# Input projection on one core: two token groups share each weight tile, in two PSUM banks by turns

## The edit

In `group(g)` the loop over the four token groups becomes a loop over two pairs. Inside a pair each weight tile (a slice `k` and a part) is multiplied with the two token groups one after the other, so that consecutive matmuls write two banks by turns. Both banks are awaited ahead of the pair, and each gets its `out_ready` from its own last matmul; `w_used` is signalled in the last pair. Nothing else in the kernel differs.

```diff
             def group(g):
                 for m in range(TG):
-                    for t in range(BANKS):
-                        pe.wait_ge(evacuated[t], TG * g + (m + 1))
-                        first, final = (m, t) == (0, 0), (m, t) == (TG - 1, BANKS - 1)
+                    for pair in range(BANKS // 2):
+                        ts = (2 * pair, 2 * pair + 1)
+                        for t in ts:
+                            pe.wait_ge(evacuated[t], TG * g + (m + 1))
+                        first, final = (m, pair) == (0, 0), (m, pair) == (TG - 1, BANKS // 2 - 1)
                         for k in range(KT):
                             if first:
                                 pe.wait_ge(w_lo_done, KT * g + (k + 1))
                             for n, (w_part, u_part) in enumerate(PARTS):
                                 w, u = (w_hi, w_lo)[w_part], (uT_hi, uT_lo)[u_part]
-                                mm = pe.matmul(po[t][:], w[:, k, m * P:(m + 1) * P],
-                                               u[:, k, t * GROUP:(t + 1) * GROUP],
-                                               start=(k == 0 and n == 0), stop=(k == KT - 1 and n == 2))
+                                for t in ts:
+                                    mm = pe.matmul(po[t][:], w[:, k, m * P:(m + 1) * P],
+                                                   u[:, k, t * GROUP:(t + 1) * GROUP],
+                                                   start=(k == 0 and n == 0), stop=(k == KT - 1 and n == 2))
+                                    if k == KT - 1 and n == 2:
+                                        mm.then_inc(out_ready, 1)
                             if final and k < KT - 1:
                                 mm.then_inc(w_used, 1)
-                        mm.then_inc(out_ready, 1)
```

## The program it belongs to

```python
SEQ, D_MODEL = 2048, 1024
N_IN = 4 * 512 + 5 * 512 + 2 * 4          # nine column groups of 512 and eight gate columns
u = _rmsnorm(h, pre_norm_w[i])            # (2048, 1024)
proj = u @ w_in[i]                        # (1024, N_IN) weights
sb_q, sb_k, sb_v, sb_z, ml_q, ml_k, ml_v, ml_o, ml_z, ml_i, ml_f = _split_cols(proj)
qk = jax.nn.silu(_causal_conv(jnp.concatenate([ml_q, ml_k], axis=-1), ml_conv_w[i], ml_conv_b[i]))
```

## Baseline

| what | value |
|---|---|
| time, median of 3 runs | 1812.4 us (1810.38 to 1812.85) |
| span of the profiled execution | 1808.6 us |
| TensorE matmuls (PE) | 1761.9 us busy, 97% of the span, 8972 |
| TensorE weight loads (PEld) | 1437.3 us busy, 8972, beside the matmuls |
| VectorE (DVE), ScalarE (ACT) | 1119.1 us (62%), 991.3 us (55%) |
| the changed line, L529 | 1024 + 512 matmuls, from 116.6 to 472.1 us |

### One profiled run, no edit

One profiled execution on the slowest core, in us unless ns is written; L12 is line 12 of the kernel. 1 busy time (PEld: TensorE's weight loads), 2 busy tenths in 40 slices (PEclk: granted clock), 3 DMA queues, 4 the chain that ended last, 5 costly groups with the idle time before them and its releaser, 6 DMA issues. The chain is left out here.

```text
span 1808.6 us, 28177 instructions
## 1 busy us (share of the span) xinstructions
PE 1761.9 (97%) x8972; PEld 1437.3 (79%) x8972; DVE 1119.1 (62%) x1776; ACT 991.3 (55%) x2041; POOL 680.6 (38%) x942
## 2 busy tenths in 40 slices
PE   7999999999899999999999999998999999999998
PEld 6888888878577887888878887886788888788887
DVE  5431214555479898979797979894666666533333
ACT  5431213322277787878787878784677776411111
POOL 1100000000147777777777777772234444200000
PEclk9999999999999999999999999999999999999999
DMA  6677766121394647454656453735555454422220
GB/s 199 163 192 215 232 186 186 52 87 47 126 282 131 172 144 212 135 175 135 174 171 185 135 176 127 249 118 190 169 193 159 162 189 139 162 77 79 81 82 40
DMA packets 193733, 277.05 MB, mean 153 GB/s; under 512 B 66684, under 2 KB 128380, under 8 KB 184408
## 3 DMA queue, kind: packets, MB, share of 16 engines
q1 hardware_dynamic: 190952, 265.19, 47.8%
q0 software_dynamic: 2672, 10.52, 1.7%
HBM read 187.41 MB, written 88.26 MB: 152 GB/s over the span
## 5 line engine op out<-in xcount | busy, mean ns | idle before, releaser
L975 PE MATMUL b_late<-w_split,spare 128*128 128x512 f32 x1416 | 411.4, 415 | 2.5 <-ACT b_p_out L1057 2.3
L756 POOL TENSOR_TENSOR b_a_lo<-b_aT,b_a_hi 128x512 fp32r<-128x512 f32 (+2 forms) x312 | 354.8, 1137 | 25.0
L1138 DVE TENSOR_TENSOR_SCAN b_buf<-b_y,b_buf 128x511 f32<-128x511 f32 (+2 forms) x320 | 357.9, 1118 | 9.1
L529 PE MATMUL a_po<-uT_hi,w_split 128*128 128x512 f32 x1024 | 318.6, 392 | 2.3 <-DVE w_split L397 2.3
L975 PEld LDWEIGHTS b_late<-w_split,spare 128*128 128x128 f32 x1416 | 243.4, 190 | 40.5 <-issue 4.6
L752 POOL CAST b_a_hi<-b_aT 128x512 fp32r<-128x512 f32 (+1 forms) x320 | 182.1, 569 | 179.1 <-PE b_o L949 147.6
L1148 DVE SCALAR_TENSOR_TENSOR b_buf<-b_buf,b_y 128x512 f32<-128x512 f32 (+2 forms) x320 | 187.9, 587 | 70.0 <-PE b_y L935 69.0
L529 PEld LDWEIGHTS a_po<-uT_hi,w_split 128*128 128x128 f32 x1024 | 193.0, 188 | 46.4 <-DVE w_split L397 2.7
L1034 ACT ACTIVATE b_aT<-b_turned 128x512 f32<-128x512 f32 (+1 forms) x320 | 170.3, 532 | 67.6 <-POOL b_a_lo L756 60.1
L529 PE MATMUL a_po<-uT_lo,w_split 128*128 128x512 f32 x512 | 201.6, 394 | 0.0
L1043 ACT ACTIVATE b_buf<-b_y 128x512 f32<-128x512 f32 (+2 forms) x320 | 171.3, 535 | 50.1 <-PE b_y L929 47.7
(11 more groups left out here) (244 smaller groups left out, 3359.6 us busy)
## 6 DMA issues: line engine op xcount, KB each, us to landing
spare<-u_pair SPq DMA_DIRECT2D x62, 1024.0 KB, 5.4
proj_n<-b_p_out SPq DMA_DIRECT2D x59, 256.0 KB, 5.7
c_gates<-proj_n SPq DMA_DIRECT2D x16, 768.0 KB, 4.5
w_raw<-in_w_in POOLq DMA_DIRECT2D x5, 2048.0 KB, 10.1
x_in<-in_x SPq DMA_DIRECT2D x16, 512.0 KB, 3.9
qk_hi<-stage_hi SPq DMA_DIRECT2D x32, 256.0 KB, 2.6
qk_lo<-stage_lo SPq DMA_DIRECT2D x32, 256.0 KB, 2.9
u_pair<-uT_hi SPq DMA_DIRECT2D x16, 512.0 KB, 3.7
```

The costliest lines, as they stand in the source:

```text
L529: mm = pe.matmul(po[t][:], w[:, k, m * P:(m + 1) * P], u[:, k, t * GROUP:(t + 1) * GROUP], start=(k == 0 and n == 0), stop=(k == KT - 1 an ...
L756: nc.gpsimd.tensor_tensor(lo[:, cols], raw, hi[:, cols].bitcast(F32), ALU.subtract).then_inc(lo_done, 1)
L975: mm = pe.matmul(late[:], u_in[f % US][:, u_part, k, :], w[:, k, :], start=(i == 0), stop=(i == PASSES - 1))
L1138: nc.vector.tensor_tensor_scan(down, y[u % YS][:, 1:keys][:, ::-1], down, b[:, keys - 1:keys], ALU.add, ALU.subtract).then_inc(log_done, 1)
```

## On the chip

New time over old: 1.0066, so slower.

The changed kernel takes 1824.1 us against 1812.4 us: a ratio of 1.0066, 95% interval 1.0052 to 1.0080, or 11.7 us slower.

What follows compares the result with a forecast made beforehand. TensorE was taken to set the pace in the four transposed groups. The terms 2.1 + 2.1 + 4.1 - 2.25 + 2 + 3, about 11 less overlaps, gave +9.5 us: 1822 us, range 1802 to 1826.

Steps and rivals of the forecast that it cites:

- the pace of the matmuls unchanged: In the four transposed groups, matmuls keep 0.228 us each; reuse of weights and changing banks alike leave the rate.
- strongest other way: All 1,536 matmuls: alternating banks or repeated weights remove 15 ns each, saving 23 us, about 1799 us; faster given 0.22.
- first two group ends, wait for the first split piece: TensorE waits from eviction start: 1.40 us to split start plus one piece, 0.68, giving 2.1 us at each end.
- third end, with a convolution ahead of the split: End of the first convolved group: TensorE waits 3.44 plus 0.61, 4.1 us, as a convolution precedes the split.
- old wait for the last piece goes: End of the first convolved group: the earlier wait for the last split piece, 2.25 us of idle time, disappears.
- clock behind the waits: Old idle came with granted clock 0.98 over 80 us, 1.6 us lost; two stalls more make 3 us.
- hand-over to attention: After the last group, whose final convolution falls behind the splits: 2 us allowed.
- allowance for what overlaps hide: Over the whole sum: about 11 us less what the shadows hide, taken as +9.5 us.

## Review

### Why the prediction was right

The forecast was 1822 us in a range of 1802 to 1826, with the pace of the matmuls unchanged and the loss at the end of each column group, where the next group's weights are split; the kernel took 1824.1 us against 1812.4. That mechanism is the one the runs showed.

**The main cause.** The change makes the third and the fourth bank of a group's last channel tile fill together. ScalarE and VectorE empty the third before they split the next group's weights, so that split, formerly done while the fourth bank's matmuls ran, begins only when TensorE has run out of work: its waits for split weights rose from 2.3 to 7.5 us, the slow clock behind them cost 3.4 us more, and the wait at attention's first score matmul grew by 3.9 us, because the last store ahead of attention's loads fell behind the splits. With the splits put ahead of that eviction, and every pair kept, TensorE waited for no split weight and the kernel took 1807.1 us, 0.9983 of the kernel before. With the pairs undone in the last channel tile alone it took 1806.4 us. So the loss stands at the group ends, and none in the pairs.

**The pace was expected to stay, and stayed.** The prediction took a row where 16-column weights loaded in 0.1 us and the matmuls still followed 0.23 us apart, and concluded that the load does not set the pace and that using the same weights twice in a row changes nothing. After the change 351 matmuls still took 80 us, each with its load. That two banks by turns bring nothing was argued only in the prediction, and is now measured by the same row; the forecast's strongest other way, 23 us from the 15 ns by which a matmul exceeds its columns, did not come. The Trainium skill, page "TensorE: Matmul & The Clock Gate", section "Back-to-back issue gap", says that the spacing in a stream of loads and matmuls is set by both together and gives about 131 ns for 512 columns. This trace does not agree: it shows 228 ns with loads of 188 ns and about 231 ns with loads of 94 to 98 ns, and the measurement decides.

**The terms of the sum.** A piece is one of the eight slices of the next group's weights; the hand-over runs from the last gate matmul to attention's first score matmul.

| term | forecast, us | measured, us |
|---|---|---|
| first two group ends, wait for the first split piece | 2.1 each | 1.78 each |
| third end, with a convolution ahead of the split | 4.1 | 3.98 |
| old wait for the last piece goes | -2.25 | -2.3 |
| clock behind the waits | 3 | 3.4 |
| hand-over to attention | 2 | 3.9 |
| allowance for what overlaps hide | -1.5 | 0 |
| sum (measured: start of attention) | 9.5 | 12.5 |

The first two ends were read a little too long. The row behind them gave seven pieces in 4.76 us, but there VectorE was kept waiting between pieces, since TensorE lets go of a slice only every three matmuls, 0.69 us. Unhindered, the seven take 4.29 us, 0.61 each, and the first starts 1.24 instead of 1.40 us after the eviction.

The hand-over was the term most off. The forecast saw that the last convolution falls behind the splits, and guessed the price. The price had two parts: the first query load is issued 1.5 us later against the end of the gate matmuls, and then lands 2.4 us slower. The early loads of attention, held back by the same late store, were issued 4.1 instead of 7.9 us ahead of it; that the two collide on the DMA engines is likely but not shown by itself. With the last group's banks emptied ahead of its splits, and so the store earlier, the wait there went from 11.5 back to 7.5 us and attention started 3.8 us earlier.

The allowance of 1.5 us for overlaps had no row behind it and was wrong: the terms added up. The 0.8 us between 12.5 at the start of attention and the 11.7 of the medians lie within the spread of the executions (1810.38 to 1812.85 us before, 1822.79 to 1824.79 after) and were not traced further. So the nearness of 1822 to 1824.1 us rests on the mechanism: the waits at the group ends came out within 0.4 us each, and the hand-over and the allowance account for most of the 3 us by which the sum was short.

**The clock doubled a short wait.** The prediction took the loss from one earlier wait and counted two more like it. Behind each wait the granted clock was 0.83 over 10 us, so 1.7 us of work was lost, as much as the 1.78 us of the wait itself at the first two ends. The times bear this out without the clock: the four groups took 8.8 us longer, 5.2 of them waits, which leaves 1.8 us for each of two more dips. With eight matmuls of no use put into each of the three gaps (1.8 us, the whole of the first two and part of the third) the splits came no earlier, but the clock stayed at 1.00 and the four groups took 4.5 us less. The Trainium skill, page "TensorE: Matmul & The Clock Gate", section "HAM oscillation — how this bites in real kernels", prices slow time at half its length (one minus 1.2/2.4). The trace agrees as far as it goes: 3.4 us at 1.2 GHz would cost 1.7, and the times give 1.8. That every wait brought a dip was partly luck, as the last section shows: a wait of 1.77 us can also leave the clock alone.

### What to carry to other kernels

Reordering the producer so that two buffers complete together moves the moment at which its consumers can start, and a consumer with other work queued behind a buffer, such as preparing the next operands, delivers that work late. Before pairing, write down what each engine does between the last two completions and put what the producer needs next ahead of it; here one moved eviction turned 11.7 us of loss into 3.1 us of gain. Count a wait of TensorE together with the clock that may fall behind it, and do not take the weight load for the limit because it is busy 82% of the time: a load of half the length left the pace where it was (231 and 228 ns).

### What the runs showed of the hardware that was not expected

- A wait does not always bring the clock down. After the change 1.78 us of idle time were followed by 0.83 over 10 us at the first end; with 1.8 us of matmuls put into the gap at each end, 2.2 us of idle time were left at the third, and the clock there stayed at 1.00. With the last group's eviction moved, which touches none of these ends, a wait of 1.77 us at the second end kept 1.00 over its 10 us, and the third lost 3.4 us of work instead of 1.7, so that the three together lost the same 5.1 us:

```profile
295.00:305.00 10.00, 8.23 (x36) 6.46 (x35) 6.10 (x10) 5.22 (x10) 0.88 (x1) 1.00 0.38 125
385.00:395.00 10.00, 6.01 (x18) 4.52 (x17) 7.77 (x14) 5.75 (x11) 0.00 (x0) 0.72 0.14 52
395.00:405.00 10.00, 10.00 (x42) 8.11 (x42) 2.69 (x5) 1.73 (x3) 0.88 (x1) 0.94 0.47 166
```

- A weight load of 16 columns takes 94 to 98 ns here and one of 128 columns 188 ns at the full clock: an eighth of the columns, half the time.
